# A fused attention, convolution and MLP layer: one row of x, one weight block and one convolution tap moved

**Profiler page.** One profiled execution on the slowest core, in us unless ns is written; L12 is line 12 of the kernel. 1 busy time (PEld: TensorE's weight loads), 2 busy tenths in 40 slices (PEclk: granted clock), 3 DMA queues, 4 the chain that ended last, 5 costly groups with the idle time before them and its releaser, 6 DMA issues.

```text
span 2293.7 us, 42667 instructions; the slowest of 8 cores (2280.4 to 2293.7 us)
## 1 busy us (share of the span) xinstructions
PE 2197.1 (96%) x13127; PEld 1278.0 (56%) x13324; DVE 1492.3 (65%) x2098; ACT 1055.4 (46%) x1871; POOL 821.9 (36%) x905
## 2 busy tenths in 40 slices
PE   4999999999998999998999999999999999999998
PEld 3555555555554888885666666644444444444443
DVE  4654256777777788886666666687566675555564
ACT  2652255655563333342455555468788771111111
POOL 0011297756532677763111111200000123444443
PEclk9999999999999999999999999999999999999999
DMA  9978547477866679667555554555656555444442
GB/s 263 258 227 238 163 138 208 127 181 206 206 156 191 183 149 160 132 200 253 168 184 184 184 184 152 186 207 160 169 137 148 184 175 211 182 167 183 166 165 111
DMA packets 128020, 415.53 MB, mean 181 GB/s; under 512 B 11316, under 2 KB 61620, under 8 KB 107448
## 3 DMA queue, kind: packets, MB, share of 16 engines
q1 hardware_dynamic: 104904, 319.45, 42.8%
q0 software_dynamic: 21168, 90.19, 18.1%
q10 hardware_dynamic: 1728, 3.15, 0.4%
HBM read 314.17 MB, written 155.19 MB: 205 GB/s over the span
## 4 chain that ended last, share of the span: by engine, by line
PE 87%; DMA 5%; DVE 3%; issue 3%; ACT 1%; POOL 1%; SPq 0%; DVEq 0%; ACTq 0%; POOLq 0%
PE ps L511 18%; PE ps L633 17%; PE ps L607 16%; PE ps L380 13%; PE ps L253 6%; PE ps L525 4%; PE ps L566 4%; DMA big<-x 3%; PE ps L532 2%; PE ps L447 1%; DMA big<-hTd 1%; PE ps L406 1%; PE ps L421 1%; DMA big<-wsd 1%; PE ps L579 1%
## 5 line engine op out<-in xcount | busy, mean ns | idle before, releaser
L511 PE MATMUL ps<-big 128*128 128x256 bf16 x4144 | 465.2, 273 | 9.4 <-DVE big L1150 4.2
L511 PEld LDWEIGHTS ps<-big 128*128 128x128 bf16 x4144 | 403.5, 98 | 71.1 <-issue 17.8
L607 PE MATMUL ps<-big 128*128 128x512 bf16 x1756 | 386.3, 379 | 5.6 <-DVE big L1599 1.5
L633 PE MATMUL ps<-big 128*128 128x512 bf16 x1756 | 385.4, 379 | 3.9 <-DVE big L1642 1.1
L380 PE MATMUL ps<-big 128*128 128x512 bf16 x1484 | 353.4, 380 | 3.0 <-issue 0.2
L607 PEld LDWEIGHTS ps<-big 128*128 128x128 bf16 x1792 | 174.6, 98 | 216.4 <-issue 7.7
L633 PEld LDWEIGHTS ps<-big 128*128 128x128 bf16 x1792 | 175.2, 98 | 213.9 <-issue 2.9
L380 PEld LDWEIGHTS ps<-big 128*128 128x128 bf16 x1536 | 143.2, 98 | 144.4 <-issue 2.7
L2025 POOL TENSOR_TENSOR big<-big 128x512 bf16<-128x512 f32 x64 | 85.6, 1338 | 352.8 <-DVE big L1208 352.6
L1348 DVE TENSOR_TENSOR big<-ps,big 128x384 f32<-128x384 f32 (+1 forms) x192 | 121.1, 631 | 131.7 <-PE ps L408 131.7
L253 PE MATMUL ps<-big 128*128 128x512 bf16 x748 | 173.6, 386 | 12.4 <-DVE big L1308 4.9
(11 more groups left out here) (187 smaller groups left out, 3265.3 us busy)
## 6 DMA issues: line engine op xcount, KB each, us to landing
big<-x SPq DMA_DIRECT2D x64, 512.0 KB, 7.1
fd<-big SPq DMA_DIRECT2D x128, 256.0 KB, 3.1
big<-fd SPq DMA_DIRECT2D x32, 1024.0 KB, 7.0
big<-wsd SPq DMA_DIRECT2D x34, 896.0 KB, 8.0
big<-hsd SPq DMA_DIRECT2D x15, 1792.0 KB, 14.4
big<-w_ada SPq DMA_DIRECT2D x24, 1024.0 KB, 8.6
wsd<-big POOLq DMA_DIRECT2D x20, 1024.0 KB, 8.5
x1s<-big SPq DMA_DIRECT2D x32, 512.0 KB, 4.6
```

Source lines behind the costliest of these rows:

```text
L511: mm = E.matmul(self.psf(b)[:, s * 256:(s + 1) * 256], lhsT=self.ws[tiles[s]][:, wi, k, :], rhs=h[:, hi, k, :], start=first and s == 0 and ...
L607: mm = E.matmul(self.psf(b), lhsT=self.w1t[q][:, wi, k, c * 128:(c + 1) * 128], rhs=h[hi][:, k, :], start=first and k == 0, stop=k == 3, s ...
L633: mm = E.matmul(self.psf(b), lhsT=rows[:, j, :], rhs=self.w2t[q][:, c, wi, :], start=first and j == 0, stop=j == 15, skip_group_check=True)
```

**Old kernel.**

| | before |
|---|---|
| time, median of 3 (lowest to highest) | 2291.86 us (2291.72 to 2328.53) |
| profiled execution, its own time | 2295.23 us |
| its span (slowest core; all cores) | 2293.7 us (2280.4 to 2293.7) |
| TensorE matmul busy | 2197.1 us (96%) |
| VectorE busy | 1492.3 us (65%) |
| ScalarE busy | 1055.4 us (46%) |
| GpSimd busy | 821.9 us (36%) |
| chain that ended last: TensorE, DMA, VectorE | 87%, 5%, 3% |

**Task.**

```python
mod = (silu(c) @ w_ada + b_ada)               # shift1, scale1, gate1, shift2, scale2, gate2
h = rmsnorm(x, g_norm_mix) * (1.0 + scale1) + shift1
q, k, v, cb, cc, cx, g_a, g_b = split(h @ w_in)
# mixer A: three groups of 4 heads, (window, dilation) = (128,1), (512,4), (2048,16)
o_attn = denominator-weighted sum over groups of dilated_window_attention(q, k, v)
y_attn = o_attn @ w_branch_attn
# mixer B: causal convolution of 3 taps
u = causal_short_conv(cc * cx, conv_w)
y_conv = (cb * u) @ w_branch_conv
merged = sigmoid(g_a + ba) * y_attn + sigmoid(g_b + bb) * y_conv
x = x + gate1 * (merged @ w_out)
h2 = rmsnorm(x, g_norm_mlp) * (1.0 + scale2) + shift2
x = x + gate2 * (square(relu(h2 @ w_mlp_in)) @ w_mlp_out)
return rmsnorm(x, g_norm_final)
```

**Modification.** Three edits. The load of the third group's value weights, issued from GpSimd's queue, goes from the end of chunk 1 to the first store of chunk 2. In the convolution of the first 512 positions, the first tap (z times a weight per channel, 128x512, for 8 blocks) goes from GpSimd to ScalarE; its place in ScalarE's order is ahead of the exp of the same step. The load of row 3 of x, of 512 KB, goes behind the eight loads of w_ada on the queue of SyncE.

```diff
--- before.py
+++ after.py
@@ -886,6 +886,8 @@
 
     def act_conv(self, E, t, n):
         c, m = divmod(n, 3)
+        if m == 1:
+            self.act_tap0(E, c)
         if m:
             return
         b = self.wait_full(E, ('cc', t, c))
@@ -899,6 +901,15 @@
 
 
         self.wait_free(E, ('o', t, ('P3', 'P4')[n // 2], n % 2))
+
+    def act_tap0(self, E, c):
+
+        E.wait_ge(self.sem('head'), c + 1)
+        self.wait_free(E, ('cx', 0, c))
+        if c >= 2:
+            self.wait_free(E, ('cb', 0, c - 2))
+        E.activation(out=self.ub[c % 2], in_=self.z[:, 0:512], func=AF.Copy,
+                     scale=self.convw[:, c * 3:c * 3 + 1]).then_inc(self.sem('tap0'), 1)
 
     def act_square(self, E, t, n):
         i = (n + 2) % 4
@@ -1698,13 +1709,13 @@
         for c in range(9):
             for q in range(len(self.v_units(c)) // 4):
                 self.pool_v(E, c, 4 * q)
+                if c == 2 and q == 0:
+                    E.dma_start(out=self.wv[2], in_=io['wv'][2]).then_inc(sem('wv2'), 16)
                 g = self.v_group(c, 4 * q)
                 if g in EARLY_LOAD:
                     self.pool_wload(E, EARLY_LOAD.index(g))
                 if self.early_sum(g, 0):
                     self.pool_wstore(E, self.early_sum(g, 0)[0])
-            if c == 1:
-                E.dma_start(out=self.wv[2], in_=io['wv'][2]).then_inc(sem('wv2'), 16)
             if c == 4:
                 self.pool_wq(E, 0)
                 self.pool_wq(E, 1)
@@ -1997,7 +2008,7 @@
 
     def pool_conv(self, E, c):
         sem = self.sem
-        z, u, cr = self.z, self.ub[c % 2], self.carry[c]
+        z, cr = self.z, self.carry[c]
         if c == 0:
             self.wait_full(E, ('qk', 11, 15))
         else:
@@ -2005,11 +2016,6 @@
             E.wait_ge(sem('tap0'), c)
         E.memset(z[:, 0:2], 0.0).then_inc(sem('head'), 1)
         self.wait_free(E, ('cx', 0, c))
-        if c >= 2:
-            self.wait_free(E, ('cb', 0, c - 2))
-        E.wait_ge(sem('head'), c + 1)
-        E.tensor_scalar(out=u, in0=z[:, 0:512], scalar1=self.convw[:, c * 3:c * 3 + 1], scalar2=0.0, op0=ALU.mult,
-                        op1=ALU.add).then_inc(sem('tap0'), 1)
         E.tensor_copy(out=cr, in_=z[:, 512:514]).then_inc(sem('carry'), 1)
 
     def pool_gate(self, E, t, f):
@@ -2034,13 +2040,13 @@
         for out, name in ((self.c_sb, 'ccol'), (self.id32, 'ident'), (self.cols, 'cols'), (self.bgate, 'bgate'),
                           (self.convw, 'convw')):
             E.dma_start(out=out, in_=io[name]).then_inc(sem('small'), 16)
-        for i in range(4):
+        for i in range(3):
             self.sp_row(E, i)
         for cg in range(4):
             for h in range(2):
                 E.dma_start(out=self.wst[cg][:, 4 * h:4 * h + 4, :], in_=io['w_ada'][cg][:, 4 * h:4 * h + 4, :]
                             ).then_inc(sem('wst%d' % (2 * cg + h)), 16)
-        for i in range(4, 8):
+        for i in range(3, 8):
             self.sp_row(E, i)
         for c in range(9):
             if c < 6:
```

**Estimate beforehand.** TensorE is busy nearly the whole span, so a lasting loss must be longer idle time of it, here at the start. 2291.9 + 20.4 (late sums) - 5 (given back), tap 0, makes 2307 us, range 2299 to 2314.

**After the run.** The edit cost 0.74% of the run time.

The changed kernel takes 2307.59 us in the median (2306.04 to 2589.29, 6 runs) against 2291.57 us of the kernel before beside it (6 runs). The ratio is 1.0074, 95% interval 1.006 to 1.0087: slower by 17.0 us (0.0074 x 2291.6), at least 13.7 and at most 19.9 us. The profiled execution took 2311.08 us, with a span of 2309.5 us on its slowest core (2298.2 to 2309.5 over the cores).

What follows compares the result with a forecast made beforehand.

Steps and rivals of the forecast that it cites:

- late start of 20.4 us: Start of the kernel: sums over w_ada end near 63.6 us instead of 43.2 us, shifting all after them.
- 5 us given back: Value stage: 5 us taken back from TensorE's idle 3.7 us (60 to 75 us) and 5.1 us (110 to 150 us).
- The main cause: Start: VectorE normalizes rows 0 to 3 before the sums over w_ada, without whose modulation no value product starts.
- the 5.9 us of waits: Sums over w_ada: 5.9 us of waiting before the change, taken off 26.1 us to give 20.2 us without waits.
- The first gap: Value stage, 60 to 75 us: TensorE idled 3.7 us; rows 4 to 7 and first value weights then already in SBUF.
- The second: Value stage, 110 to 150 us: TensorE idled 5.1 us, where the DMA engines are near full load.
- the third weight block: Value stage: the later third weight block is counted among the 5 us taken back.
- The tap: Convolution: eight small products go from GpSimd to ScalarE, exp behind them; counted 0, give or take 2 us.
- The strongest way to end not slower: DMA-bound value stage catches up nearly all 20 us, convolution gains 2 us: 2291 us; no separate chance given.

**Why the prediction was right, and where its steps weren't.**

The forecast was 2307 us, by a late start of 20.4 us less 5 us given back; 2307.6 us was measured. The mechanism was right. That the total is so close is in part luck, as the delay was 5.7 us longer than forecast and a gain of about 5 us, counted as 0, made up for it.

**The main cause held.** The prediction said that VectorE, running in program order, must normalize row 3 before it begins the sums over w_ada, so that a late row makes the modulation and the first value product late. Loading row 3 behind w_ada alone makes the kernel 23.4 us slower (ratio 1.0102, interval 1.0085 to 1.0119) and the first value product 26.1 us later. With the loads left like that and only the order changed, the sums ahead of row 3, the first value product came 2.9 us later than before instead of 26.1, the kernel took 2294.5 us where the kernel before took 2290.4 to 2296.0 us, and the mean span of a core was 2285.6 us against 2286.2 us. So a late row ahead of the sums in VectorE's order is the cause of the 17.0 us by which the changed kernel is slower. By the Trainium skill, PSUM — Partial Sum Buffer, section Engine vs sequencer instructions, the queues of ScalarE, VectorE and GpSimd are strict FIFO; the trace agrees, with 32.3 us in which VectorE did nothing, and by whose end all four sums had been made in the kernel before.

**The delay was undersized.** The prediction let row 3 land at 40.5 us, when the last block had landed before. Its square began only at 47.6 us, the sums began at 50.4 us instead of 43.4 us and ended at 69.5 us instead of 63.6 us. Their length, 19.1 us for a forecast of 20.2 us, was nearly right; the 5.9 us of waits that the forecast took off were those of one of the two lines of the sums. The seven microseconds are contention with the first two blocks of value weights. When these were held until row 3 had landed, its square began at 39.7 us, 7.9 us earlier than with the row alone, and the kernel was only 0.55% slower than before (interval 0.35% to 0.75%). Before the change row 3 was loaded while nothing was in GpSimd's queue. By the Trainium skill, DMA: Bandwidth & Descriptors, section Issuing engines are not separate DMA queues, transfers started by different engines run on the same 16 DMA engines and interleave; the trace agrees, with 78.6% of the engines' time taken by the value weights and 22.7% by the queue of row 3 between 38 and 50 us, in 211 and 216 packets.

**The return was near in size, but not where it was looked for.** 5 us were counted in the value stage: the idle time of TensorE between 60 and 75 us, and part of that between 110 and 150 us. With the row moved alone the mean span of a core grew by 22.0 us (2308.2 against 2286.2 us) for the 26.1 us of delay, so some 4 us came back over the whole kernel; the value stage gave 2.9 us of it, and 2.6 us with the whole change. The first gap did close: in the first 25 us after the first value product TensorE lacked 2.7 us on the mean core before and 1.0 us after, since rows 4 to 7 and the first weights are there. The second didn't: from 50 to 75 us after the first product TensorE lacked 4.2 us before and 4.1 us after, with the DMA engines near full in both (shares of 1.00 and 0.98). In the row that the prediction read, of 110 to 150 us before, their share was 0.77, which isn't near full. Four buffers for rows let the loads run only one chunk ahead, and between 60 and 75 us the DMA engines moved nothing. Moving the third weight block, which the prediction put among the 5 us, did nothing that can be measured: with the tap and the later block the kernel was at 0.9982 of the time before (interval 0.9973 to 0.9992), with the tap alone at 0.998 (0.9969 to 0.9991). Where the rest of the 4 us comes back is not shown; in the attention heads, where it may be, single executions differ by as much.

**The tap was counted as 0, give or take 2 us, and is worth 4.6 us (2.1 to 7.1).** With the first tap on ScalarE alone the kernel is at 0.998 of the time before. The prediction looked at how long the eight products take and at exp behind them in ScalarE's order, and not at what GpSimd does next. In the kernel before, the tap put GpSimd's addition beside VectorE's second tap, whose eight instructions took 1216 ns in the median on one core and up to 2022 ns; after the move they took 786 ns in the median and up to 1251 ns. TensorE then waits 3.9 us less in and just behind the convolution, on the mean of all cores too. That the addition beside the second tap makes these waits is read from the traces; no run changed it by itself. By the Trainium skill, SBUF — State Buffer, section Who interferes with whom, a VectorE instruction with two SBUF inputs contends with a GpSimd instruction that reads SBUF; the second tap is such a one, and the trace agrees: before, the four with no GpSimd instruction beside them took 0.73 to 0.76 us, the four beside an addition 1.67 to 2.02 us.

Put together, by the mean span of a core: the row costs 22.0 us, the tap gives back 5.2 us (2281.0 against 2286.2 us), which makes 16.8 us, and 17.0 us (13.7 to 19.9) was measured for the whole change. The strongest way to end not slower, that the value stage catches up all 20 us, didn't come. No kernel with a first product more than 2 us late got back more than 4.3 us by the last value product.

**What to carry to other kernels.**

Before a load is moved back, look for the first instruction that needs it in the order of its engine, and at everything behind that instruction: a load of 0.5 MB cost 22 to 23 us here because 19 us of ready work stood behind it, and once that work went ahead of the load's first user it cost nothing that could be measured. A short delay can be free: with row 3 behind half of w_ada the first value product came 5.5 us late and the mean span of a core grew by about 1 us, give or take 2. A transfer placed last in its queue doesn't land as soon as the work ahead of it is done; here it came some 7.5 us later, as another queue shared the engines. And when a small instruction moves off an engine, price what it lets that engine do earlier, and which neighbour that then no longer disturbs.

**What wasn't expected of the hardware.**

- Two blocks of value weights that are converted on the way, 1 MB each in SBUF, held up a load of 0.5 MB on another queue by 7.9 us. Between 38 and 50 us the queue of the value weights took 78.6% of the DMA engines' time for 1.60 MB, the other 22.7% for 0.78 MB. Both moved nearly as many packets, 211 and 216; a packet of the first held an engine 3.5 times as long.
- VectorE's second tap (128x512 f32, two inputs in SBUF) ended 0.55 us after the end of GpSimd's addition which had begun ahead of it, 1.77 us in all; with nothing of GpSimd beside it it takes 0.73 to 0.79 us. In the seven steps looked at in which the two overlap, by 0.45 to 1.48 us, it lasts longer by the overlap less 0.2 us. ScalarE's tap of the same size ran beside the same addition in the step shown, and took 711 to 723 ns in all eight.
